# Seven expert rows of each tile dealt from attention, projection and queries to the search and what follows it

**Trace summary.** One profiled execution on the slowest core, in us unless ns is written; L12 is line 12 of the kernel. 1 busy time (PEld: TensorE's weight loads), 2 busy tenths in 40 slices (PEclk: granted clock), 3 DMA queues, 4 the chain that ended last, 5 costly groups with the idle time before them and its releaser, 6 DMA issues.

```text
span 3802.1 us, 42729 instructions
## 1 busy us (share of the span) xinstructions
PE 2950.5 (78%) x13748; PEld 1709.4 (45%) x13748; DVE 2844.4 (75%) x5871; ACT 1259.3 (33%) x3875; POOL 1538.0 (40%) x1323
## 2 busy tenths in 40 slices
PE   7999989777877887787778776877786768776546
PEld 4655636354543454354526452635263526352112
DVE  2121448789869987998798879887988798789785
ACT  2212133334422442343234324332433243423223
POOL 1333124434443443344344433543344344435554
PEclk9999988898888888888898888879988898888779
DMA  8323459999999999999999999999999999999998
GB/s 267 105 97 137 167 209 425 421 424 376 414 425 424 370 408 425 407 388 411 424 401 381 424 425 384 394 426 422 386 383 426 421 367 409 426 424 381 427 427 370
DMA packets 239124, 1409.31 MB, mean 371 GB/s; under 512 B 27427, under 2 KB 52771, under 8 KB 91430
## 3 DMA queue, kind: packets, MB, share of 16 engines
q0 software_dynamic: 170784, 1223.91, 77.7%
q1 hardware_dynamic: 57046, 164.97, 11.3%
q10 hardware_dynamic: 11072, 17.70, 1.4%
HBM read 1373.56 MB, written 34.17 MB: 370 GB/s over the span
## 4 chain that ended last, share of the span: by engine, by line
DVE 30%; PE 23%; DMA 20%; issue 7%; ACT 4%; POOL 2%; DVEq 0%; POOLq 0%; PEldq 0%; ACTq 0%
DMA ex_rows<-experts,mx_expert 18%; DVE ex_rows L1684 12%; PE mx_ps L1670 9%; DVE mx_acc L1694 4%; DMA mx_ex<-w_out 2%; PE mx_ps L1072 2%; PE mx_ps L1037 2%; POOL ex_rows L1629 2%; PE mx_ps L1084 2%; PE mx_ps L1075 1%; DVE mx_pqb L1435 1%; DVE mx_fac L1436 1%; PE mx_ps L1313 1%; DVE mx_pqb L1433 1%; DVE mx_pqb L1375 1%
## 5 line engine op out<-in xcount | busy, mean ns | idle before, releaser
L1629 POOL DMA_INDIRECT ex_rows<-experts,mx_expert x1152 | 1405.7, 1220 | 1882.9 <-PE mx_ps L1670 1059.3
L1670 PE MATMUL mx_ps<-ex_rows,ex_diag 128*128 128x512 f32 x2572 | 1397.7, 686 | 445.4 <-ACT ex_diag L1650 437.1
L1684 DVE CUSTOM_DVE_ANT_0 ex_rows<-ex_rows,mx_acc 128x1024 f32<-128x1024 f32 x1152 | 1378.2, 1222 | 368.2 <-DMA ex_rows<-experts,mx_expert 347.2
L1670 PEld LDWEIGHTS mx_ps<-ex_rows,ex_diag 128*128 128x128 f32 x2572 | 517.6, 216 | 1168.7 <-issue 1161.6
L1640 ACT ACTIVATE ex_coef<-ex_coef 128x1 f32<-128x1 f32 x1152 | 219.0, 201 | 1786.1 <-DVE ex_coef L1684 1784.2
L1694 DVE SCALAR_TENSOR_TENSOR mx_acc<-ex_rows,ex_coef,mx_acc 128x1024 f32<-128x1024 f32 x509 | 653.1, 1283 | 49.0 <-ACT ex_coef L1643 34.7
L1493 PE MATMUL mx_ps<-pj_w,pj_hT 128*128 128x432 f32 x768 | 292.7, 540 | 5.5 <-ACT mx_acc L1506 4.7
L1643 ACT ACTIVATE ex_coef<-ex_coef,mx_gate 128x1 f32<-128x1 f32 x1152 | 283.1, 284 | 10.8
L1650 ACT ACTIVATE ex_diag<-cn_ident,ex_coef 128x128 f32<-128x128 f32 x643 | 242.5, 394 | 10.3
L1493 PEld LDWEIGHTS mx_ps<-pj_w,pj_hT 128*128 128x128 f32 x768 | 147.0, 195 | 137.8 <-issue 135.1
L1533 POOL TENSOR_TENSOR st_split<-mx_acc 128x432 f32<-128x432 f32 (+1 forms) x40 | 41.3, 1032 | 261.9 <-ACT mx_acc L1506 223.8
(11 more groups left out here) (324 smaller groups left out, 3636.9 us busy)
## 6 DMA issues: line engine op xcount, KB each, us to landing
mx_fac<-w_q SPq DMA_DIRECT2D x46, 512.0 KB, 13.8
mx_ex<-w_out SPq DMA_DIRECT2D x36, 512.0 KB, 9.8
mx_ex<-w_q SPq DMA_DIRECT2D x36, 512.0 KB, 20.4
ex_rows<-experts,mx_expert POOLq DMA_INDIRECT x1152, 14.8
proj_rows<-mx_acc ACTq DMA_DIRECT2D x48, 216.0 KB, 1.9
mx_p_cur<-w_q SPq DMA_DIRECT2D x19, 512.0 KB, 16.1
mx_xs<-w_q SPq DMA_DIRECT2D x19, 512.0 KB, 18.9
mx_fac<-w_out SPq DMA_DIRECT2D x18, 512.0 KB, 17.1
```

The costliest lines, as they stand in the source:

```text
L1629: pool.indirect_dma_start(rows[:, g % RING, :], None, A["experts"], bass.IndirectOffsetOnAxis(expert[:, t % 2, s:s + 1], 0))\
L1670: last = pe.matmul(bank(6 + c), diag[:, diags.due(t, n) % DIAGS, :], up[:, r, c * 512:(c + 1) * 512], start=n == 0, stop=n == len(on_pe(t) ...
L1684: dve.tensor_tensor_reduce(out=down[:, r, :], in0=down[:, r, :], in1=tn[:, :], scale=1.0, scalar=0.0, op0=ALU.mult, op1=ALU.add, accum_out ...
```

**Starting point.**

| what | value |
|---|---|
| median of 3 runs | 3796.66 us (3795.98 to 3803.21) |
| the profiled execution | 3803.87 us, span 3802.1 us |
| TensorE busy | 2950.5 us (78%) |
| VectorE busy | 2844.4 us (75%) |
| ScalarE busy | 1259.3 us (33%) |
| GpSimd busy | 1538.0 us (40%) |
| moved by DMA | 1409.31 MB, mean 371 GB/s |
| chain that ended last | VectorE 30%, TensorE 23%, DMA 20%, issue 7% |

**Reference program.**

```python
def peer_block(t, w_q, key1, key2, down, up):
    q = (t @ w_q).reshape(T, PEER_HEADS, 2, PEER_HALF)
    ...
    v1, i1 = lax.top_k(s1, PEER_TOPK)
    v2, i2 = lax.top_k(s2, PEER_TOPK)
    cand_s = (v1[..., :, None] + v2[..., None, :]).reshape(T, PEER_HEADS, PEER_TOPK * PEER_TOPK)
    ...
    best_s, pos = lax.top_k(cand_s, PEER_TOPK)
    gate = jax.nn.softmax(best_s, axis=-1)
    u = jnp.take(down, expert, axis=0)
    act = jax.nn.gelu(jnp.einsum('thed,td->the', u, t), approximate=False)
    vv = jnp.take(up, expert, axis=0)
    return jnp.einsum('the,thed->td', gate * act, vv)
```

**Change tried.** Only the numbers in `STAGES` differ. An entry (last mark, slots, share) deals so many slots over the marks up to that one, and the share says what part of them VectorE adds; TensorE adds the rest. Marks 29 to 38 are attention, 39 to 42 the output projection, 43 to 47 the queries, 48 to 51 and 52 to 59 the search, 60 to 67 the look-up of the experts' numbers, 68 to 71 what follows. The sum stays 128.

```diff
-          (38, 21, 0.4),
-          (42, 9, 0.7),
-          (47, 16, 0.8),
-          (51, 4, 0.3),
-          (59, 8, 0.0),
-          (67, 11, 0.0),
-          (71, 3, 0.2),
+          (38, 19, 0.4),
+          (42, 8, 0.8),
+          (47, 12, 0.9),
+          (51, 5, 0.3),
+          (59, 10, 0.0),
+          (67, 13, 0.0),
+          (71, 5, 0.2),
           (MARKS + 1, 1, 0.2), (MARKS + 2, 0, 0.2), (MARKS + 3, 4, 0.2), (END, 4, 0.2))
```

**Outcome.** Faster: a run takes 1.7% less time than it did.

The kernel took 3737.35 us (median, 3733.58 to 3740.76) against 3799.93 us of the kernel before (median of four executions; 3796.66 us above was that of the first three): ratio 0.9832, 95% interval 0.982 to 0.9844, 62.6 us less. The forecast was 3775 us and its range ended at 3752. Span of the profiled execution: 3733.8 us.

What follows compares the result with a forecast made beforehand. DMA engines bound the tile from attention to the key search, VectorE the look-up; seven tiles times 3.7 us of idle transfer time filled is 26 us, less a few for new waits, giving 3775 us, range 3752 to 3802.

Steps and rivals of the forecast that it cites:

- The time can fall only by transfer time that lies idle now: Whole tile: its bytes stay the same, so only transfer time now idle can be won.
- 3.7 us per tile to be filled in the look-up and just behind it: Two windows from 2336 to 2360 us, at 335 and 387 GB/s against 426: 3.7 us idle, filled by more slots.
- The hole in the next tile's first marks waits for TensorE's additions, so none of it is counted: From 2372 us, 176 GB/s: waits for TensorE's late additions, deal unchanged; counted as none, though a less full ring may fill some.
- The early stretch may lose 17.2 us of transfers per tile, the later one gains 8.5 us of VectorE: Seven slots of 2.46 us leave the transfer-bound stretch; the later one gains 7 dot products of 1.22 us and takes the transfers.
- Less a few for new waits: Whole kernel: a few us taken off the 26 us gain of seven tiles for new waits, giving 3775 us.
- Projection and queries, bound by their own chain, may give back only some 5 us: Bound by matmuls and weights, they give back 5 us while search pays 8.5: 25 us more, 3821 us; chance of slower 0.16.

**Why the prediction was right in its mechanism and wrong in its size.**

**The main cause.** The change made the kernel 62.6 us faster (0.9832) because transfer time that had lain idle was used. Six tiles move the same 899 MB before and after; they took 2215 us at a mean of 406 GB/s and then 2151 us at 418. At 427 GB/s, the rate of the full stretches, that is 109 us of lost transfer time before and 45 after, and the 64 us between them are the gain of that stretch.

With the same bytes, time and mean rate are tied to each other by arithmetic, so what shows the cause is the stage in which the lost time lay. Cut at the same instructions of VectorE in each of the six tiles, the lost transfer time (length less bytes at 427 GB/s) was, in us per tile:

| stage | before | the change | slots taken from RWKV instead | slots given to RWKV instead |
|---|---|---|---|---|
| RWKV and attention | 4.5 | 3.9 | 12.6 | 0.8 |
| projection and queries | 0.6 | 0.5 | 0.5 | 0.5 |
| key search | 0.5 | 0.1 | 0.1 | 0.1 |
| candidates, look-up and what follows | 3.9 | 0.1 | 0.3 | 1.8 |
| the next tile's first marks | 8.6 | 3.0 | 7.3 | 7.0 |
| sum | 18.1 | 7.6 | 20.8 | 10.3 |

Of the 10.5 us that the change won per tile, 5.6 lay in the next tile's first marks and 3.8 in the look-up and around it.

Six other deals of the 128 slots fit the account; bytes stay at 898 to 900 MB:

| deal | whole kernel, us | ratio | six tiles, us | GB/s |
|---|---|---|---|---|
| slots taken from RWKV instead | 3822.57 | 1.0059 | 2233 | 403 |
| only VectorE's share of additions changed | 3801.58 | 1.0006 | 2217 | 406 |
| two slots from queries to behind the look-up | 3799.24 | 0.9999 | 2213 | 406 |
| the change made twice | 3761.53 | 0.9905 | 2176 | 413 |
| the slots given to RWKV instead | 3750.81 | 0.9874 | 2168 | 415 |
| five slots, to search and look-up | 3746.61 | 0.9868 | 2163 | 416 |
| the change | 3737.35 | 0.9832 | 2151 | 418 |

**"The time can fall only by transfer time that lies idle now."** Right: no deal moved fewer bytes, no stretch shown ran above 428 GB/s, and what a deal won or lost is the idle time of its stages. The Trainium skill, page "Perfetto Trace Analysis", section "Optimization Strategy", says that a kernel can have several regimes whose most-contended engine differs, and that interleaving the regimes may help. This case's trace agrees: slots left stretches that were full at 423 to 427 GB/s for one in which VectorE was busy 26.38 of 27 us at 387 GB/s.

**3.7 us per tile to be filled in the look-up and just behind it.** Right. In the tile looked at, candidates and look-up ran at 401 GB/s for 43 us and what followed at 376 for 9 us: 2.6 + 1.1 = 3.7 us idle; after the change both run at 425 to 427. Over six tiles 3.9 us per tile became 0.1. VectorE, nearly full there already, paid for the additional dot products (from its first search instruction on, the key search went from 33 to 35 us, candidates and look-up from 43 to 46, what follows from 9 to 11), and the queries gave back more (56 to 41 us).

**The hole in the next tile's first marks waits for TensorE's additions, so none of it is counted.** This step failed, and it is the larger term: over the six tiles the hole fell from 8.6 to 3.0 us per tile, 5.6 us that the prediction put at nothing, though it named the possibility. In the tile looked at, one of those that gained most, that stretch went from 357 to 409 GB/s over 59 us: idle time of 9.7 us became 2.5. The wait itself stayed, since its marks were not changed, but it need not leave the DMA engines idle. Before, GpSimd sent four fetches from the start of mixing on and then waited 12.14 us, in which the rate fell to 250 GB/s. After, seven fetches went out up to the wait, three more, 3 x 2.46 = 7.4 us of transfers, and in the 6.78 us of waiting the rate was 425 GB/s. About half of the shortening of the wait is luck of the tile: with the same four fetches it took 9.38 us in a tile where TensorE's granted clock stayed at 2.4 GHz, and 12.14 where the clock was at 1.2 GHz for a part of it (0.72 in the mean). But with seven fetches the rate was 425 to 429 GB/s through the wait in all six tiles, with waits of 5.7 to 9.2 us and a clock of 0.68 to 1.00 in them, while with four it had been 221 to 380 in the same tiles. In the tile that follows the first expert tile, whose table was not changed, four fetches and a wait of 7.1 us stand in both traces, and its first marks run at 353 GB/s in both.

**The early stretch may lose 17.2 us of transfers per tile, the later one gains 8.5 us of VectorE.** Both prices came out near. In the tile looked at, RWKV to queries took 207 us instead of 225, and key search to the next tile's first marks 151 instead of 144: 18 less and 7 more. The difference of the two prices, 8.7 us, would have given 61 us over seven tiles, near the 62.6 measured; counting only 3.7 us of idle time as fillable cut it to 26.

**"Less a few for new waits."** This took some 4 us off, and no new loss of that size showed: after the change no stage lost more transfer time per tile than before, and RWKV and attention run at 415 GB/s before and after.

**Projection and queries, bound by their own chain, may give back only some 5 us.** Not at seven slots: the projection stayed at 23 to 24 us, but the queries went from 56 to 41 us and were full at 423 GB/s both times. Taking more from them did not help: over the six tiles they took 42.0 us each with seven slots moved and 41.9 with fourteen. At fourteen the key search behind them fell from 425 to 373 GB/s, and the kernel came out slower than with seven, 3761.53 us. So the danger was real, one step further on.

**VectorE's additions.** The new shares also spare VectorE 16 additions of 1283 ns. With the shares alone changed to the same number of additions the kernel took 3801.58 us, ratio 1.0006: no part of the gain.

**Where the slots come from counts as much as where they go.** That the receiving stages alone decide did not hold. With the same seven slots put in the same places but taken from the RWKV marks, RWKV and attention fell from 415 to 387 GB/s and became only 9 us shorter (146 to 137), while the seven slots are 17.2 us of transfers; the kernel took 3822.57 us, 1.0059 of the time before. With the slots taken from attention, projection and queries but given to RWKV, it took 3750.81 us. The queries stream weights at the full rate beside the slots, and could give; RWKV and attention had idle time of their own (4.5 us per tile), and RWKV could not give.

**What stays open.** How far the first marks fill is not settled by the count of fetches alone: with six up to the wait they lost 4.7 us per tile in the deal of five slots, and 7.3 where the slots came from RWKV. And that two slots behind the look-up gain nothing alone, but something on top of the five, is measured; that the transfers had caught up by then is the reading of the windows, not tried by itself.

**What to carry to other kernels.**

Where a stream of transfers is dealt in between other work, cut the steady state into stages and write down for each the rate against the full rate: the sum of the missing bytes is all that another deal can win. Take pieces out of stages that run at the full rate, give them to those below it, and look at the next stage for what a fuller queue carries over, since a wait costs transfers nothing while enough of them are outstanding. Stop when a giving stage, or the one behind it, falls below the full rate.

**What the runs showed of the hardware.**

Gathered expert rows and streamed weights together ran at 423 to 428 GB/s wherever VectorE, TensorE and the ring left them work, in every deal tried, whatever the mix of the two. The Trainium skill, page "DMA: Bandwidth & Descriptors", section "Specifications", gives 435 GB/s as the ceiling on the side of the on-chip memory and about 358 GB/s as a core's share of its main memory. The first fits these rows; the second does not bind here, with one core running at 423 to 428.
